# Decoder block with experts: where the conv output projection, a table load and the last root stand

**Profile.** The page is one execution under the profiler, slowest core; times in us unless marked ns, Lnnn a source line. Parts: engine busy times, 40 slices in busy tenths (PEclk is TensorE's granted clock), DMA queues, the critical chain, the costliest instruction groups (busy, mean ns, idle before and its releaser), DMA issues.

```text
span 393.9 us, 4876 instructions; the slowest of 8 cores (389.9 to 393.9 us)
## 1 busy us (share of the span) xinstructions
PE 263.5 (67%) x1890; PEld 135.1 (34%) x1890; DVE 198.1 (50%) x505; ACT 101.0 (26%) x192; POOL 95.5 (24%) x99
## 2 busy tenths in 40 slices
PE   6999999999989999885978433323731233312544
PEld 2888253663325775442434211111210011100211
DVE  1729944424472001419352299999844444443643
ACT  3776943411347113110121301111000000001212
POOL 3248000000000000004640336363862444320000
PEclk9899999999999999986777756555556565556555
DMA  6999999999999999996999999999999999999991
GB/s 194 329 310 345 347 324 336 326 339 341 345 342 336 344 344 328 344 336 221 280 339 332 339 341 340 337 346 334 333 337 330 332 344 345 334 344 330 345 304 70
DMA packets 19662, 126.73 MB, mean 322 GB/s; under 512 B 2452, under 2 KB 2836, under 8 KB 5304
## 3 DMA queue, kind: packets, MB, share of 16 engines
q0 software_dynamic: 9504, 67.11, 50.5%
q1 hardware_dynamic: 9416, 58.27, 43.8%
q10 hardware_dynamic: 720, 1.05, 1.0%
HBM read 126.17 MB, written 0.26 MB: 321 GB/s over the span
## 4 chain that ended last, share of the span: by engine, by line
PE 44%; DMA 23%; DVE 18%; issue 7%; ACT 5%; POOL 1%; POOLq 1%; DVEq 0%; ACTq 0%
DMA uv_first<-in_experts,last_rows 11%; DMA uv_first<-in_experts,expert 10%; PE bank L1386 10%; PE bank L1170 9%; DVE junk_d L1099 8%; PE bank L1191 5%; PE bank L1192 4%; PE bank L1193 4%; PE bank L1361 2%; PE bank L1186 2%; DMA ring<-in_k_first 2%; DVE ms L880 1%; PE bank L1221 1%; PE bank L1224 1%; PE bank L1227 1%
## 5 line engine op out<-in xcount | busy, mean ns | idle before, releaser
L490 POOL DMA_INDIRECT ring<-in_experts,expert x26 | 30.3, 1164 | 168.4 <-DVE expert L1055 141.4
L1386 PE MATMUL bank<-ring,spread 128*32 128x256 f32 x208 | 24.4, 624 | 42.4 <-DVE spread L1110 42.4
L1170 PE MATMUL bank<-ring,xT_own 128*64 128x512 f32 x192 | 43.4, 597 | 0.0
L1099 DVE CUSTOM_DVE_ANT_0 junk_d<-ring,xd 128x1024 bf16<-128x1024 f32 x26 | 31.9, 1225 | 22.8 <-DMA ring<-in_experts,expert 21.4
L749 ACT ACTIVATE hid<-dots,rs 128x4 f32<-128x4 f32 (+2 forms) x20 | 6.0, 299 | 128.0 <-DVE dots L1099 128.0
L1386 PE MATMUL bank<-home,spread 128*32 128x256 f32 x96 | 11.0, 614 | 28.7 <-DVE spread L1110 28.7
L1386 PEld LDWEIGHTS bank<-ring,spread 128*32 128x32 f32 x208 | 8.7, 164 | 56.1 <-DVE spread L1110 47.8
L563 ACT ACTIVATE k_rot<-bank 32x512 f32<-32x512 f32 x32 | 18.9, 590 | 14.7 <-PE bank L1193 11.0
L1099 DVE CUSTOM_DVE_ANT_0 junk_d<-home,xd 128x1024 bf16<-128x1024 f32 x12 | 14.7, 1225 | 14.1 <-DMA home<-in_experts,expert 13.8
L1170 PEld LDWEIGHTS bank<-ring,xT_own 128*64 128x64 f32 x192 | 12.9, 136 | 25.7 <-issue 25.6
L490 POOL DMA_INDIRECT home<-in_experts,expert x12 | 13.2, 1098 | 34.1 <-PE bank L1386 32.0
(11 more groups left out here) (247 smaller groups left out, 540.9 us busy)
## 6 DMA issues: line engine op xcount, KB each, us to landing
ring<-in_weights SPq DMA_DIRECT2D x40, 1024.0 KB, 16.2
late<-in_weights SPq DMA_DIRECT2D x4, 1024.0 KB, 28.9
home<-in_weights SPq DMA_DIRECT2D x4, 1024.0 KB, 19.6
x_sb<-in_x_tok SPq DMA_DIRECT2D x4, 512.0 KB, 16.3
uv_home<-in_weights SPq DMA_DIRECT2D x2, 1024.0 KB, 21.8
x_g<-in_x_rest SPq DMA_DIRECT2D x3, 512.0 KB, 9.9
ring<-in_k_first ACTq DMA_DIRECT2D x4, 256.0 KB, 9.5
ring<-in_k_next SPq DMA_DIRECT2D x2, 512.0 KB, 14.1
```

Source lines behind the costliest of these rows:

```text
L490: pool.indirect_dma_start(out=dst, out_offset=None, in_=table, in_offset=bass.IndirectOffsetOnAxis(ap=rows, axis=0)).then_inc(landed, 16)
L1099: v.tensor_tensor_reduce(junk_d[:], uv_slot(s)[:, 0:D], xd[:, set_of(s)], 1.0, 0.0, ALU.mult, ALU.add, accum_out=dots[:, s:s + 1]).then_in ...
L1170: last = pe.matmul(bank[half * OWN:(half + 1) * OWN, b], lhs(2 * part + c), w[:, c, half], start=fresh and part == 0 and c == 0, stop=part ...
L1386: last = pe.matmul(bank[at_quarter(g), b, 0:QW], lhs, w[:, g * QW:(g + 1) * QW], start=start, stop=stop)
```

**Timings so far.**

- median of 3 runs: 395.78 us (394.67 to 413.15)
- the profiled execution: 395.96 us
- its span, slowest core: 393.9 us (cores: 389.9 to 393.9)
- PE (TensorE) busy: 263.5 us, 67%
- DVE (VectorE) busy: 198.1 us, 50%
- ACT (ScalarE) busy: 101.0 us, 26%
- DMA: 126.73 MB, mean 322 GB/s
- chain that ended last: PE 44%, DMA 23%, DVE 18%, issue 7%, ACT 5%

**Computes.**

```python
xn = rms_norm(h, norm1_g)
cb, cc, cu, q, k, v, g_conv, g_attn = split(xn @ w_in)
y_conv = (cb * causal_dwconv3(cc * cu)) @ w_out_conv            # "co"
y_attn = diff_attention(rotary(q), rotary(k), v) @ w_out_attn   # "ao"
mixed = sigmoid(g_conv) * y_conv + sigmoid(g_attn) * y_attn
h = h + mixed @ w_o                                             # "wo"
h = h + peer_ffn(rms_norm(h, norm2_g))   # top 16 of 128x128 product keys, 8 heads: rows of u and v are gathered
out = rms_norm(h, final_norm_g)
```

**Patch.** Four things. The wait before co's part 0 is for five row maxima instead of eight. Co's part 1 moves from between the last transpose of pT and the rows to behind the values, ahead of parts 2 and 3, and its load moves behind the loads of v. ScalarE evaluates a sigmoid of one column before the last pT copy, so that the table is loaded there. In the last norm the two sums (one for ScalarE's root, one for VectorE's mean) are signalled each by itself, and the root waits for the first alone.

```diff
--- before.py
+++ after.py
@@ -73,7 +73,7 @@
 SCORE_BANKS = (4, 0, 5, 1)
 LOADS = chunks("k", [0, 1, 2]) + [(n, i) for i in range(3) for n in "cu"]
 LOADS += chunks("k", [3]) + [("c", 3), ("u", 3)] + chunks("b") + chunks("q") + chunks("gc") + chunks("ga")
-LOADS += chunks("co", [0, 1]) + chunks("v") + chunks("co", [2, 3]) + chunks("ao") + chunks("wo") + chunks("p0") + chunks("p1")
+LOADS += chunks("co", [0]) + chunks("v") + chunks("co", [1, 2, 3]) + chunks("ao") + chunks("wo") + chunks("p0") + chunks("p1")
 NCHUNK = len(LOADS)
 
 USES = [(name, part) for name, part in LOADS if name != "k"]
@@ -164,7 +164,7 @@
         junk_a = sb("junk_a", [P, D], BF16)
         stat = sb("stat", [P, 4])
         eps = sb("eps", [P, 1])
-        warm = sb("warm", [P, 2])
+        warm = sb("warm", [P, 3])
         std = sb("std", [P, 4])
         ms_eps = sb("ms_eps", [P, 4])
         rs_0 = sb("rs_0", [P, 4])
@@ -670,6 +670,7 @@
                 exp(2 * p + 1)
                 if p:
                     pT_split(p - 1)
+            act.activation(warm[:, 2:3], eps[:], ACT.Sigmoid)
             pT_split(PAIRS - 1)
             act.wait_ge(w_used, sec_done("gc"))
             act.activation(sgc[:], bank[:, 3], ACT.Sigmoid).then_inc(gates_out, 1)
@@ -757,7 +758,7 @@
 
             def last_root(k):
 
-                act.wait_ge(f_sum, k + 1)
+                act.wait_ge(f_sum, 2 * k + 1)
                 act.activation(std[:, k:k + 1], bank[:, SUM_BANKS[0], k:k + 1], ACT.Sqrt, scale=1.0 / D, bias=eps[:, 0:1])\
                     .then_inc(f_std, 1)
 
@@ -1116,7 +1117,7 @@
 
                 dve.wait_ge(f_sq, k + 1)
                 own.after(v.tensor_tensor(o_gain[:, k], bank[:, Y_BANKS[k], 0:QW], rows_sb[:, 1], ALU.mult))
-                dve.wait_ge(f_sum, k + 1)
+                dve.wait_ge(f_sum, 2 * k + 2)
                 own.after(v.tensor_scalar(ms_eps[:, 0:1], bank[:, SUM_BANKS[1], k:k + 1], -0.5 / D, -0.5 * EPS, ALU.mult, ALU.add))
                 dve.wait_ge(f_std, k + 1)
                 own.after(v.reciprocal(rs_0[:, 0:1], std[:, k:k + 1]))
@@ -1326,14 +1327,13 @@
             turn_prob(1)
             gate_parts("ga", 2, range(2, 4))
             turn_prob(2)
-            pe.wait_ge(max_ready, KT)
+            pe.wait_ge(max_ready, 5)
 
             def mix_conv(part):
                 project_part("co", part, 4, lambda c: bzT[:, c // J, c % J])
 
             mix_conv(0)
             turn_prob(3)
-            mix_conv(1)
 
 
             def rows_under(c):
@@ -1375,6 +1375,7 @@
             values(DC - 1)
 
 
+            mix_conv(1)
             mix_conv(2)
             mix_conv(3)
             pe.wait_ge(o_ready, J)
@@ -1505,8 +1506,7 @@
 
                 pe.wait_ge(f_sq, k + 1)
                 for b in SUM_BANKS:
-                    last = pe.matmul(bank[:, b, k:k + 1], pair, stat[:, k:k + 1], start=True, stop=True)
-                last.then_inc(f_sum, 1)
+                    pe.matmul(bank[:, b, k:k + 1], pair, stat[:, k:k + 1], start=True, stop=True).then_inc(f_sum, 1)
 
             for s in range(SLOTS):
                 g = group_of[s]
```

**After the run.** About level: a run takes 0.27% more time than it did.

The changed kernel takes 396.54 us (median of 42 runs), the one before 395.69 us (42 runs): ratio 1.0027, 95% interval 1.0014 to 1.0039. At 395.7 us that is 1.1 us lost (0.55 to 1.5), where +0.2 us was forecast.

What follows compares the result with a forecast made beforehand. Bound by the attention, mixing and first routing chain until about 177 us, then full DMA engines to 387 us. Terms -0.9 + 1.2 - 0.1 = +0.2 us gave 395.9 us, range 394.7 to 397.2; within 2% 0.97.

Steps and rivals of the forecast that it cites:

- The sigmoid table load hides in ScalarE's idle time, and TensorE then limits: first values about 0.9 us earlier.: Before the last pT_hi copy: load and dummy (1.28 + 0.2 us) fit ScalarE's 1.84 us idle; first values 0.9 us earlier.
- The third part of co behind the values costs 1.85 us less 0.6 us of slack, 1.2 us.: TensorE behind the values: three co parts instead of two, partly hidden in 0.61 us idle for o_n; +1.2 us.
- Running part 0 early fills a gap and shifts nothing.: Co's part 0 ahead of the last maxima: no shift, since the last transpose waits for VectorE.
- A microsecond on that chain is roughly one of the end.: Attention, mixing and first routing, until about 177 us, set the first expert row request; a microsecond there is roughly one overall.
- The last root starts earlier and wins 0.1 us, since VectorE's mean still waits for the second sum.: Last norm: root may start half of 1.01 us earlier, but the mean stood only 0.29 us before the reciprocal; -0.1 us.
- The strongest way to be wrong: the weight queue runs dry, 3 us.: Wo's part 3 load waits some 11 us longer; one missing megabyte costs 3 us, giving 399 us; given little chance.

**Why the prediction was right in direction, by luck, and too small in size.**

The main cause of the loss: with co's part 0 run early and its part 1 moved away, TensorE idles 2.15 us before the last transpose of pT and 1.41 us behind it, its granted clock falls from 1.00 to 0.50 on all four cores that can be compared (0 to 3), and the row products (pT with all tokens), which are on the chain to the first gather, run slowly, at up to 0.63 us each instead of 0.40. With dummy products in those two holes and everything else of the change kept, the clock stayed at 1.00 on all eight cores, the first values (the products with v) came 2.1 us earlier, and the kernel took 394.33 us, 0.9970 of the kernel before instead of 1.0027.

The forecast was 395.9 us, a loss of 0.2, in a range of 394.7 to 397.2; measured were 396.54 us and a loss of 1.1 (0.55 to 1.5). That the sign came out right is luck: the forecast took TensorE's clock as full, and with the clock kept full the same change is not slower but 1.2 us faster (0.5 to 1.9). Offsets below are counted from the start of the third transpose of pT.

- *The sigmoid table load hides in ScalarE's idle time, and TensorE then limits: first values about 0.9 us earlier.* The first half held: the load ran at 117.81 to 119.09, ahead of the last pT copy at 119.64. The rows started 6.74 us behind the third transpose, 0.4 us earlier than the 7.13 before. The second half failed: it reckoned 5.7 us for two row groups, as if the clock stayed full. They took 7.3 us on core 3 and 8.5 on core 0, and the first values came 0.7 to 2.0 us later than the 13.3 us of before. With dummy products in the holes they came at 12.4, the 0.9 us earlier of the forecast.
- *The third part of co behind the values costs 1.85 us less 0.6 us of slack, 1.2 us.* Right in kind, 0.2 us too dear: with the clock kept up, the stretch from the first values to the turn of o_n took 30.84 us against 29.82 before, 1.0 us more. O_n's turn was then 43.3 us behind the third transpose against 43.1, so it came 0.1 us later (forecast 0.3).
- *Running part 0 early fills a gap and shifts nothing.* This step failed, and with it the silent one that taking part 1 away leaves the rows at full speed. No instruction behind part 0 waits for it, but it joined two short idle stretches of TensorE (1.59 and 0.49 us) into one of 2.15 us right ahead of critical work. With its old wait put back the clock fell on five of eight cores instead of on all the cores that could be compared, and the ratio was 1.000; that interval, 0.9977 to 1.0023, still overlaps the change's own. With part 1 put back instead, and part 0 early, the clock still fell on six of eight. In the kernel before it fell on two of eight, with one profiled execution of each kernel to go by. So either move alone went with more falls than before, but how the loss divides between them was not settled.
- *A microsecond on that chain is roughly one of the end.* Only partly. In the kernel before, TensorE waited on five of eight cores for a weight part of the first expert query that landed at 169.7 to 172.6 us, 0.39 to 1.61 us long. On the four cores of the changed kernel it did not wait there. A later chain fills that wait first: the turn of o_n moved by 1.7 to 3.0 us against a core of before with a full clock, the mean first gather only by 0.8 us (64.8 to 65.6), and the time by 1.1. TensorE's timeline of the kernel before, core 1, at that wait:

```profile
170.33 0.61 PE L1386 MATMUL bank<-home,hgT 128*32 128x256 f32 x8
172.55 0.64 PE L1386 MATMUL bank<-home,hgT 128*32 128x256 f32 x8 [1.61 <-DMA home<-in_weights]
```

- *The last root starts earlier and wins 0.1 us, since VectorE's mean still waits for the second sum.* Right: 1.41 us from the sums to the reciprocal became 1.32.
- *The strongest way to be wrong: the weight queue runs dry, 3 us.* It did not; the DMA share stayed at 0.97 to 1.01 from 130 to 160 us. TensorE waited for no weight on cores 0 to 3 from 125 us to the first gather. The loss came by the clock, at which the forecast put no price.

The table load and the root alone, with co left where it was, took 394.48 us (ratio 0.9967, 0.9945 to 0.9990): the two useful parts of the change were more than paid away by the other two. That is 1.3 us where 0.6 can be accounted for (0.5 at the turn of o_n, 0.1 at the root), and the rest stays open. What also stays open: the kernel with dummy products is 1.2 us (0.5 to 1.9) faster than the kernel before, while its turn of o_n stands no earlier than on a core of before with a full clock. Its first gather comes 1.0 us earlier on average (63.8 against 64.8). Three things can be seen that lengthened the way there in the kernel before: the same fall of the clock on two cores (1.0 us each), a clock of 0.81 on two others from about 163 us on (1.9 us each), and waits for weights on five cores (0.39 to 1.61 us, against 0.16 to 1.12 on three with dummy products). The last two were not shown to follow from the change.

**What to carry to other kernels.**

Work that nothing waits for may still be useful where it stands: between two short waits it can keep TensorE's clock up for the critical products behind it (a fall on two of eight cores with it, on four of four without). Before moving such filler, read the granted clock in windows over the holes it would leave and the work behind them, on every core, and price that work at the low clock too; if the filler has to move, try dummy products in its place; here they turned a ratio of 1.0027 into 0.9970. A saving on an engine that hides behind another (here the root behind the mean) is worth only the distance between the two.

**What was unexpected of the hardware.**

- The same instructions with the same waits saw the clock fall on some cores and not on others: in the kernel before, 1.59 us of idle time ahead of co's part 0 was followed by a fall on two of eight cores. There it fell on co's part 0 and the last transpose (3.08 us instead of 1.94 for the part on core 3) and cost 1.0 us at the first values, 14.3 instead of 13.3 us behind the third transpose.
- The fall does not end in step with the work: the same rows began their first values 14.0 us behind the third transpose on cores 2 and 3, 14.9 and 15.3 on cores 1 and 0.
- A table load took 1.28 us every time. The Trainium skill, page "ScalarE activation tables: per-element evaluation and per-set limits", section "What a function is on this engine", gives 1283 ns between two functions of different sets; the trace agrees.
- From about 163 us on, some cores showed a granted clock of 0.81: all eight with the table load and root alone, two of eight before and with co's part 1 put back, none with dummy products in the holes. From o_n's turn to the first gather they took 22.05 us instead of the 20.18 of a core at full clock that waits for no weight. With one profiled execution of each kernel, whether an edit brings this is not shown.
